# Gate and up products of the first layer in two halves of 256 tokens

## The chip, the cores and the metric

The kernel runs as one program on one core of one Trainium2 chip. The metric is the device time of the program in microseconds (us), here the median of three runs.

## The reference

A stack of two layers with three kinds of token mixing and a gated feed-forward part, followed by a third block with attention, a delta rule and a mixture of experts. There are 512 tokens of width 1024, all in f32. The change touches only the feed-forward part of the two-layer stack, and of it the products with `w_gate_up`, for l = 0:

```
D_MODEL = 1024
SEQ = 512
DEPTH = 2
D_FF = -(-(8 * D_MODEL) // (3 * 256)) * 256      # 2816
...
    for l in range(DEPTH):
...
        x = x + merged @ w_out[l]
        h = _rmsnorm(x, ffn_norm[l])
        gu = h @ w_gate_up[l]
        g, u = jnp.split(gu, 2, axis=-1)
        x = x + (jax.nn.silu(g) * u) @ w_down[l]
```

## The kernel before

Activations lie transposed: features on the 128 partitions, the 512 tokens along the free axis, and 1024 features make 8 chunks. Every large product is made with rounded f32 (the profile writes fp32r where a tile of this type is written, and f32 where it is read). To keep the accuracy of f32, each operand is split into a head (the value rounded) and a rest (what rounding left), and a product is three matmuls: weight head x activation head, weight head x activation rest, weight rest x activation head. `h_head` and `h_rest` are the parts of the normed activations, `flow_head` and `flow_rest` those of the weights. A tile of the program that is neither head nor rest is plain f32, as in lines 659, 2017 and 2657.

A class `Flow` streams the weights. A *piece* is 128 x 1024 weights: a DMA brings it to one of four raw slots, ScalarE rounds it to `flow_head` (line 389), VectorE subtracts to get `flow_rest` (line 400); there are two slots of split pieces. A *unit* is one output tile: up to 24 matmuls (8 slices of 128 x 128 weights, three matmuls each) of 512 columns, accumulated in one bank, written by the generator `tensor_part` (lines 370 to 372). The order of units is that in which the program makes them; what VectorE and ScalarE do for a unit has a due time counted in slices after the unit's end, and the plan sorts by it.

`feed_forward_units` makes, for each of 22 blocks of 128 hidden features, a gate unit and an up unit, so 44 units and 44 pieces a layer. VectorE scales both from the bank (lines 1646 and 1654), ScalarE makes the tanh of the gate (1651), VectorE multiplies (1658, 1660), and the result is split into `ff_head` and `ff_rest` (1664, 1668). The down product with these follows as 8 units of 22 slices. Ahead of the first gate unit stands the product with `w_out`; its result is added to x, and VectorE makes `h_rest` of each chunk (line 1503). The first gate unit waits for `h_rest` chunk by chunk, since the operand of that unit names a mark:

```
head, rest, needs = u.operand(t)
if needs:
    pe.wait_ge(*needs)
```

After the first gate unit two plain f32 matmuls (line 1508) sum the squares for the norm; the norm's root is applied to the products when they leave the bank.

Of the kernel before, what the change touches and what calls it, by code (L numbers as in the profile page):

```python
# [24 lines left out]
P = 128  # L25
# [34 lines left out]
def f32(ap):  # L60
    return ap.bitcast(F32)
# [109 lines left out]
class Mark:  # L171
# [3 lines left out]
    def __init__(self, sems, name, total=0):  # L175
        self.sem, self.total, self.base = sems(name), total, 0
# [30 lines left out]
class Unit:  # L207
# [2 lines left out]

    def __init__(self, bank, columns, operand, dve=(), act=(), after=None, rows=None, turns=None, free=None, ticks=0):
        self.bank, self.columns, self.operand = bank, columns, operand
        self.dve, self.act, self.after = dve, act, after
        self.rows, self.turns, self.free = rows, turns, free
        self.ticks = len(columns) or ticks
        self.start = self.end = self.done = self.turn = 0


# [13 lines left out]
class Flow:  # L234
# [105 lines left out]
    def tensor_part(self):  # L340
        nc, pe, ps = self.nc, self.nc.tensor, self.ps
        seen = -1
        for m, u in enumerate(self.units):
            if u.turns:
                yield u.start
                if self.before[m] is not None and u.free is None:
                    pe.wait_ge(self.emptied, self.before[m])
                u.turns(pe, m).then_inc(self.products, 1)
            for t, (k, c) in enumerate(u.columns):
                yield u.start + t  # L350
                if t == 0 and self.before[m] is not None and u.free is None:
                    pe.wait_ge(self.emptied, self.before[m])
                if t == 0 and u.free is not None:
                    for needs in u.free():
                        pe.wait_ge(*needs)
                if k > seen:
                    seen = k
                    pe.wait_ge(self.rests, k + 1)
# [3 lines that stand above are left out]
                wh, wr = self.parts_of[self.pieces[k].slot]  # L362
                if u.rows:
                    bank, start, stop = u.rows(t)
                    nc.tensor.matmul(ps[bank][:, :], head, wh[:, c:c + S], start=start, stop=False)  # L365
                    nc.tensor.matmul(ps[bank][:, :], head, wr[:, c:c + S], start=False, stop=False)  # L366
                    last = nc.tensor.matmul(ps[bank][:, :], rest, wh[:, c:c + S], start=False, stop=stop)  # L367
                else:
                    start, stop = t == 0, t == len(u.columns) - 1
                    nc.tensor.matmul(ps[u.bank][:, :], wh[:, c:c + P], head, start=start, stop=False)  # L370
                    nc.tensor.matmul(ps[u.bank][:, :], wh[:, c:c + P], rest, start=False, stop=False)  # L371
                    last = nc.tensor.matmul(ps[u.bank][:, :], wr[:, c:c + P], head, start=False, stop=stop)  # L372
                if t == len(u.columns) - 1 or u.columns[t + 1][0] != k:
                    last.then_inc(self.products, 1)
            if u.after:
                u.after(pe)
# [75 lines left out]
def gate_and_split(k, y, sq, rs, gain, eps, gates, yh, yr, half, at, split):  # L452
# [32 lines left out]
    def vector_part():  # L485
# [21 lines left out]
        flow.dve(at(1))  # L507

    return kept, tensor_part, scalar_part, vector_part


def retention(k, l, proj, t0, ticks):
# [67 lines left out]
    def vector_part():  # L580
# [21 lines left out]
        norm_dve()  # L602

    tensor_part()
    scalar_part()
    vector_part()


def fox(k, l, proj, t0, ticks):
# [177 lines left out]
    def scalar_part():  # L787
# [55 lines left out]
        flow.act(loop(n_pairs + 2))  # L843

    tensor_part()
    vector_part()
    scalar_part()
# [671 lines left out]
def normed(k, n):  # L1519

    def operand(first):
        return lambda t: (k.act[0][:, t, :], k.act[1][:, t, :], k.h_rests.at(8 * n + t + 1) if first else None)
    return operand
# [82 lines left out]
def residual_units(k, l, src, chunks, operand, n, gain, more=None, gained=None, prepare=None, then=None):  # L1606


    nc, flow = k.nc, k.flow
    scalar_part, vector_part = norm_steps(k, n, gain)[:2]  # L1610
    for c in range(DC):
        pieces = [(flow.piece(src[c][:, k0 * P:k1 * P]), k0) for k0, k1 in zip(chunks, chunks[1:])]
        columns = [(p, q * P) for (p, k0), k1 in zip(pieces, chunks[1:]) for q in range(k1 - k0)]

        def add(v, m, c=c):
            return nc.vector.tensor_tensor(k.xT[:, c, :], k.xT[:, c, :], k.ps[flow.units[m].bank][:, :], ALU.add)

        def squares(a, m, c=c):
            scalar_part(c, flow.emptied_by(m))
            if gained:  # L1620
                gained(a, m, c)

        def rests(v, m, c=c):
            vector_part(c)
            if prepare and c == 0:
                prepare(v, m)

        k.residual_end = flow.unit(4 + c % 4, columns, operand(c == 0), [(1, add), (4, rests)],
                                   [(2, squares)] + ([(2, more)] if more and c == 0 else []))
        if then:  # L1630
            then(c)


def feed_forward_units(k, l, dram):

    nc, flow = k.nc, k.flow
    n = 2 * l + 1
    operand = normed(k, n)
    _, _, sum_part, root_part = norm_steps(k, n, None)
    for f in range(FC):  # L1640
        q = f % 2

        def scale(v, m, f=f, q=q):
            if f == 0:
                v.wait_ge(*k.roots.at(n + 1))
            return nc.vector.tensor_tensor(k.ff_gate[:, q, :], k.ps[flow.units[m].bank][:, :], k.root[:, :], ALU.mult)

        def squash(a, m, q=q):
            k.tables(EXP_TANH)
            a.wait_ge(*flow.emptied_by(m))  # L1650
            nc.scalar.activation(k.sgf[:, q, :], k.ff_gate[:, q, :], ACT.Tanh, scale=0.5).then_inc(*k.ff_squashed.up())

        def scale_up(v, m, q=q):
            return nc.vector.tensor_tensor(k.ff_up[:, q, :], k.ps[flow.units[m].bank][:, :], k.root[:, :], ALU.mult)

        def silu(v, m, f=f, q=q):
            v.wait_ge(*k.ff_squashed.at(l * FC + f + 1))
            k.dve_chain(nc.vector.scalar_tensor_tensor(k.ff_gate[:, q, :], k.sgf[:, q, :], 1.0, k.ff_gate[:, q, :],
                                                       ALU.add, ALU.mult))
            nc.vector.tensor_tensor(k.ff_up[:, q, :], k.ff_up[:, q, :], k.ff_gate[:, q, :], ALU.mult).then_inc(*k.ff_done.up())  # L1660

        def heads(a, m, f=f, q=q):
            a.wait_ge(*k.ff_done.at(l * FC + f + 1))
            nc.scalar.activation(k.ff_head[:, f, :], k.ff_up[:, q, :], ACT.Copy, scale=0.5).then_inc(*k.ff_heads.up())  # L1664

        def rests(v, m, f=f, q=q):
            v.wait_ge(*k.ff_heads.at(l * FC + f + 1))
            nc.vector.scalar_tensor_tensor(k.ff_rest[:, f, :], k.ff_up[:, q, :], 0.5, f32(k.ff_head[:, f, :]), ALU.mult,
                                           ALU.subtract).then_inc(*k.ff_rests.up())

        gate, up = flow.piece(dram["w_gate_up"][l, 2 * f]), flow.piece(dram["w_gate_up"][l, 2 * f + 1])
        flow.unit(4 + 2 * q, [(gate, c * P) for c in range(DC)], operand(f == 0), [(1 if f else 9, scale)],
                  ([(2, squash)] if f else [(1, root_part), (10, squash)]), after=None if f else sum_part)
        flow.unit(5 + 2 * q, [(up, c * P) for c in range(DC)], operand(False),
                  [(1 if f else 2, scale_up), (3, silu), (6, rests)], [(4, heads)])

    def down(first):
        return lambda t: (k.ff_head[:, t, :], k.ff_rest[:, t, :], k.ff_rests.at(l * FC + t + 1) if first else None)

    def more_tables(a, m):  # L1680
        a.wait_ge(flow.products, flow.units[m].done)
        for dst, src in ((k.w_beta, "w_beta"), (k.table_2a_sb, "tables_2a"), (k.table_2b_sb, "tables_2b"), (k.level_sb, "level_t")):
            a.dma_start(dst[:, :], dram[src]).then_inc(*k.table_2.up(16))

    last = l + 1 == LAYERS
    residual_units(k, l, dram["w_down"][l], (0, 8, 16, FC), down, n + 1,
                   k.param_2("norm_mix") if last else k.param(l + 1, "mix_norm"), more_tables if last else None)
# [1888 lines left out]
```

## Time and profile before

| | us |
|---|---|
| median of three runs | 3169.86 |
| lowest and highest run | 3167.87, 3171.47 |
| span of the profiled execution | 3170.7 |
| PE (TensorE matmuls) busy in it | 2900.4 |
| VectorE (DVE) busy | 1704.2 |
| ScalarE (ACT) busy | 1252.6 |
| gate and up products of the first layer, from their first matmul to the first of the down product | 240.91 |

The profile gives the profiled execution by its span, from the first to the last instruction; a separate device time of that execution is not given. PE stands for the matmuls and PEld for the weight loads that go with them; busy times of matmuls overlap, so the distance between two starts tells more than the length of one.

### The profile page before, as it was taken

To read this page: it belongs to the slowest core of one execution; us is meant where nothing else is said; L and a number is where in the kernel's file an instruction comes from. 1 tells how busy PE (TensorE), PEld (TensorE's weight loads), DVE (VectorE), ACT (ScalarE), POOL (GpSimd) and SP (SyncE) were. 2 spreads that over 40 slices of the span, in tenths; PEclk is the share of its full clock that TensorE was granted. 3 is DMA by queue.
4 is the path that set the end of the run, shared out by engine and by line. 5 is a ranking of instruction groups with operands and counts; after the bars stand their busy time and mean duration, and the time that the engine had idled before them with its cause. 6 is when DMAs were issued, how large, how long until landed. Compare 5 with 4: busy or idle time off the path is not lost.

```text
span 3170.7 us, 35407 instructions
## 1 busy us (share of the span) xinstructions
PE 2900.4 (91%) x13998; PEld 2291.2 (72%) x13998; DVE 1704.2 (54%) x2469; ACT 1252.6 (40%) x1913; POOL 14.8 (0%) x22
## 2 busy tenths in 40 slices
PE   6998899999999987999999999997688799969997
PEld 5566677888886666778888877775477677858885
DVE  3456535555334565355554335456574545459995
ACT  3233233333221342334332224454534434348873
POOL 0000000000000000000000000000000000000000
PEclk9999899999999999999999999998889899989998
DMA  4112113233331112022233321111110112359981
GB/s 162 47 40 63 44 41 93 97 96 100 92 124 62 44 51 63 28 89 88 98 99 114 99 94 54 60 60 47 33 47 28 45 36 87 98 216 370 396 323 53
DMA packets 96180, 307.70 MB, mean 97 GB/s; under 512 B 25744, under 2 KB 31760, under 8 KB 84240
## 3 DMA queue, kind: packets, MB, share of 16 engines
q1 hardware_dynamic: 69056, 284.88, 26.7%
q10 hardware_dynamic: 24368, 11.12, 1.2%
q0 software_dynamic: 2592, 9.44, 0.8%
q8 instruction: 112, 1.84, 0.2%
q14 instruction: 52, 0.43, 0.0%
HBM read 296.49 MB, written 8.91 MB: 96 GB/s over the span
## 4 chain that ended last, share of the span: by engine, by line
PE 77%; DVE 10%; ACT 6%; issue 4%; DMA 1%; ACTq 1%; POOL 0%; POOLq 0%; DVEq 0%
PE bank L370 19%; PE bank L372 18%; PE bank L371 18%; PE bank L365 2%; PE bank L367 2%; PE bank L366 2%; ACT flow_head L389 2%; DVE flow_rest L400 2%; PE bank L1935 1%; DVE dn L1818 1%; PE bank L2532 1%; PE bank L1238 1%; PE bank L1072 1%; PE bank L559 1%; PE bank L2017 0%
## 5 line engine op out<-in xcount | busy, mean ns | idle before, releaser
L400 DVE TENSOR_TENSOR flow_rest<-flow_raw,flow_head 128x1024 fp32r<-128x1024 f32 (+2 forms) x372 | 438.5, 1179 | 940.1 <-ACT flow_head L389 940.0
L370 PE MATMUL bank<-h_head,flow_head 128*128 128x512 f32 x2144 | 898.8, 419 | 34.2 <-DVE flow_rest L400 24.7
L371 PE MATMUL bank<-h_rest,flow_head 128*128 128x512 f32 x2144 | 846.7, 395 | 0.0
L372 PE MATMUL bank<-h_head,flow_rest 128*128 128x512 f32 x2144 | 846.3, 395 | 0.0
L389 ACT ACTIVATE flow_head<-flow_raw 128x1024 fp32r<-128x1024 f32 (+2 forms) x372 | 379.2, 1019 | 724.4 <-PE bank L372 677.2
L370 PEld LDWEIGHTS bank<-h_head,flow_head 128*128 128x128 f32 x2144 | 410.9, 192 | 155.1 <-issue 61.4
L371 PEld LDWEIGHTS bank<-h_rest,flow_head 128*128 128x128 f32 x2144 | 410.5, 191 | 92.0 <-issue 16.5
L372 PEld LDWEIGHTS bank<-h_head,flow_rest 128*128 128x128 f32 x2144 | 408.7, 191 | 89.0
L372 PE MATMUL bank<-ff_head,flow_rest 128*128 128x512 f32 x352 | 137.1, 389 | 0.0
L370 PE MATMUL bank<-ff_head,flow_head 128*128 128x512 f32 x352 | 137.1, 389 | 0.0
L371 PE MATMUL bank<-ff_rest,flow_head 128*128 128x512 f32 x352 | 137.1, 389 | 0.0
L400 DVE TENSOR_TENSOR flow_rest<-ring,flow_head 128x1024 fp32r<-128x1024 f32 x90 | 107.6, 1221 | 20.8 <-ACT flow_head L389 17.9
L400 DVE TENSOR_TENSOR late_rest<-ring,late_head 128x1024 fp32r<-128x1024 f32 x88 | 105.0, 1219 | 2.1 <-ACT late_head L389 0.4
L389 ACT ACTIVATE flow_head<-ring 128x1024 fp32r<-128x1024 f32 x90 | 94.7, 1061 | 22.0 <-PE bank L367 19.8
L389 ACT ACTIVATE late_head<-ring 128x1024 fp32r<-128x1024 f32 x88 | 93.3, 1062 | 18.9 <-PE bank L367 14.1
L370 PE MATMUL bank<-mh,flow_head 128*128 128x512 f32 x192 | 77.8, 405 | 5.9 <-DVE mr L1597 5.4
L1664 ACT ACTIVATE ff_head<-ff_up 128x512 fp32r<-128x512 f32 x44 | 27.8, 633 | 138.1 <-DVE ff_up L1660 138.1
L370 PE MATMUL bank<-yh,flow_head 128*128 128x512 f32 x96 | 43.8, 456 | 36.2 <-DVE sgf L1566 36.2
L371 PE MATMUL bank<-mr,flow_head 128*128 128x512 f32 x192 | 76.5, 398 | 0.0
L372 PE MATMUL bank<-mh,flow_rest 128*128 128x512 f32 x192 | 76.4, 398 | 0.0
L371 PEld LDWEIGHTS bank<-ff_rest,flow_head 128*128 128x128 f32 x352 | 66.1, 188 | 13.8
L372 PEld LDWEIGHTS bank<-ff_head,flow_rest 128*128 128x128 f32 x352 | 66.1, 188 | 13.7
(607 smaller groups left out, 4206.0 us busy)
## 6 DMA issues: line engine op xcount, KB each, us to landing
flow_raw<-in_w_in SPq DMA_DIRECT2D x176, 512.0 KB, 3.4
ring<-in_experts SPq DMA_DIRECT2D x84, 1024.0 KB, 7.3
flow_raw<-in_w_gate_up SPq DMA_DIRECT2D x88, 512.0 KB, 3.4
flow_raw<-in_w_down SPq DMA_DIRECT2D x32, 512.0 KB, 3.5
flow_raw<-in_w_out SPq DMA_DIRECT2D x24, 512.0 KB, 3.5
flow_raw<-in_paths SPq DMA_DIRECT2D x24, 256.0 KB, 2.6
flow_raw<-in_w_down SPq DMA_DIRECT2D x16, 384.0 KB, 3.1
flow_raw<-in_path_b SPq DMA_DIRECT2D x8, 512.0 KB, 3.4
```

What stands on the lines that cost most here:

```text
L365: nc.tensor.matmul(ps[bank][:, :], head, wh[:, c:c + S], start=start, stop=False)
L366: nc.tensor.matmul(ps[bank][:, :], head, wr[:, c:c + S], start=False, stop=False)
L367: last = nc.tensor.matmul(ps[bank][:, :], rest, wh[:, c:c + S], start=False, stop=stop)
L370: nc.tensor.matmul(ps[u.bank][:, :], wh[:, c:c + P], head, start=start, stop=False)
L371: nc.tensor.matmul(ps[u.bank][:, :], wh[:, c:c + P], rest, start=False, stop=False)
L372: last = nc.tensor.matmul(ps[u.bank][:, :], wr[:, c:c + P], head, start=False, stop=stop)
L389: nc.scalar.activation(self.parts_of[p.slot][0][:, 0:p.words], p.raw, ACT.Copy).then_inc(self.heads, 1)
L400: nc.vector.tensor_tensor(self.parts_of[p.slot][1][:, 0:p.words], p.raw, f32(self.parts_of[p.slot][0][:, 0:p.words]), ALU.subtract).then_i ...
L559: nc.tensor.matmul(ps[h // 2][b:b + HD, kt * P:S], v_tok[:, kt, h * HD:(h + 1) * HD], weighted[:, u % 4, 0:S - kt * P], start=kt == 0, sto ...
L1072: last = nc.tensor.matmul(ps[u % 4][:, q * 256:(q + 1) * 256], m[b:b + HD, jn, :], ar[b:b + HD, jn, :, :], start=True, stop=True)
L1238: last = nc.tensor.matmul(BX[c][:, m * P:m * P + n], CT[c][:, m, :], T[c][:, m, 0:n], start=True, stop=True)
L1818: ins = nc.vector.scalar_tensor_tensor(dst, k.pad[:, b, j:j + S], tap[:, j:j + 1], dst, ALU.mult, ALU.add)
```

## The change

In the first layer (l = 0) each matmul of the gate and up units is made as two, over tokens 0 to 255 and 256 to 511, with the same weights and into the two halves of the same bank. Only the first of all clears the bank's state (start), and the signal to the other engines stays on the last.

```diff
-    def __init__(self, bank, columns, operand, dve=(), act=(), after=None, rows=None, turns=None, free=None, ticks=0):
+    def __init__(self, bank, columns, operand, dve=(), act=(), after=None, rows=None, turns=None, free=None, ticks=0,
+                 halves=False):
...
+        self.halves = halves
...
+                elif u.halves:
+                    ends = t == 0, t == len(u.columns) - 1
+                    for w, x, first, done in ((wh, head, ends[0], False), (wh, rest, False, False), (wr, head, False, ends[1])):
+                        for n in range(2):
+                            to = slice(n * 256, n * 256 + 256)
+                            last = nc.tensor.matmul(ps[u.bank][:, to], w[:, c:c + P], x[:, to], start=first and n == 0,
+                                                    stop=done, skip_group_check=True)
...
-                  ([(2, squash)] if f else [(1, root_part), (10, squash)]), after=None if f else sum_part)
+                  ([(2, squash)] if f else [(1, root_part), (10, squash)]), after=None if f else sum_part, halves=l == 0)
         flow.unit(5 + 2 * q, [(up, c * P) for c in range(DC)], operand(False),
-                  [(1 if f else 2, scale_up), (3, silu), (6, rests)], [(4, heads)])
+                  [(1 if f else 2, scale_up), (3, silu), (6, rests)], [(4, heads)], halves=l == 0)
```

On PE, at the end of the last up unit of the first layer, where the down product follows (the numbers behind the names tell banks and buffers apart), there stood before:

```order
L371 MATMUL bank7<-h_rest_51,flow_head_55 128x512
L372 MATMUL bank7<-h_head_50,flow_rest_56 128x512
L370 MATMUL bank7<-h_head_50,flow_head_55 128x512
L371 MATMUL bank7<-h_rest_51,flow_head_55 128x512
L372 MATMUL bank7<-h_head_50,flow_rest_56 128x512
L370 MATMUL bank4<-ff_head_130,flow_head_55 128x512
L371 MATMUL bank4<-ff_rest_131,flow_head_55 128x512
```

And there stands now:

```order
L375 MATMUL bank7<-h_rest_51,flow_head_55 128x256 x2
L375 MATMUL bank7<-h_head_50,flow_rest_56 128x256 x2
L375 MATMUL bank7<-h_head_50,flow_head_55 128x256 x2
L375 MATMUL bank7<-h_rest_51,flow_head_55 128x256 x2
L375 MATMUL bank7<-h_head_50,flow_rest_56 128x256 x2
L379 MATMUL bank4<-ff_head_130,flow_head_55 128x512
L380 MATMUL bank4<-ff_rest_131,flow_head_55 128x512
```

Each matmul has become two neighbours with the same weights, in the place of the old one, and the down product is as it was. In the first gate unit, ahead of the norm sums on PE, the last slice waits for the last chunk of `h_rest`; this is how that place reads now:

```order
L375 MATMUL bank<-h_head,flow_head 128x256 [waits h_rests]
L375 MATMUL bank<-h_head,flow_head 128x256
L375 MATMUL bank<-h_rest,flow_head 128x256 x2
L375 MATMUL bank<-h_head,flow_rest 128x256 x2
L1517 MATMUL bank<-part,base_table 128x512 [waits norm_parts]
```

The wait stands on the first half alone, ahead of all six matmuls of the slice, as it stood ahead of three. On VectorE, ScalarE, GpSimd and SyncE the order of instructions is the same as before.

## Rows read from the trace of the kernel before

**Rows 1.** The page: busy time of PE, and the chain's shares by engine.

```profile
span 3170.7 us, 35407 instructions
...
PE 2900.4 (91%) x13998; PEld 2291.2 (72%) x13998; DVE 1704.2 (54%) x2469; ACT 1252.6 (40%) x1913; POOL 14.8 (0%) x22
...
PE 77%; DVE 10%; ACT 6%; issue 4%; DMA 1%; ACTq 1%; POOL 0%; POOLq 0%; DVEq 0%
```

**Rows 2.** Windows over the first layer's gate and up units.

```profile
core 0: us, PE busy (x) PEld busy (x) DVE busy (x) ACT busy (x) POOL busy (x), PEclk, DMA share, GB/s
567.85:572.61 4.76, 4.76 (x22) 3.75 (x20) 2.71 (x4) 2.31 (x3) 0.00 (x0) 1.00 0.22 61
572.61:575.03 2.42, 2.05 (x7) 1.24 (x7) 0.48 (x1) 0.83 (x1) 0.00 (x0) 1.00 0.28 113
575.03:808.76 233.73, 233.73 (x1032) 193.58 (x1031) 120.29 (x149) 75.73 (x90) 0.00 (x0) 1.00 0.30 96
```

**Rows 3.** Timeline of PE at the end of the first gate unit.

```profile
start us, us, engine line op out<-in xcount [idle before <-releaser]
572.38 0.39 PE L372 MATMUL bank<-h_head,flow_rest 128*128 128x512 f32 x1
573.15 0.50 PE L370 MATMUL bank<-h_head,flow_head 128*128 128x512 f32 x1 [0.37 <-DVE h_rest L1503]
```

**Rows 4.** Timeline of PE and its weight loads inside the stage.

```profile
600.00 0.39 PE L370 MATMUL bank<-h_head,flow_head 128*128 128x512 f32 x1
600.01 0.19 PEld L371 LDWEIGHTS bank<-h_rest,flow_head 128*128 128x128 f32 x1
600.23 0.39 PE L371 MATMUL bank<-h_rest,flow_head 128*128 128x512 f32 x1
600.23 0.19 PEld L372 LDWEIGHTS bank<-h_head,flow_rest 128*128 128x128 f32 x1
600.46 0.39 PE L372 MATMUL bank<-h_head,flow_rest 128*128 128x512 f32 x1
```

**Rows 5.** Groups of instructions in the window 575.03 to 808.76.

```profile
L371 PE MATMUL bank<-h_rest,flow_head 128*128 128x512 f32 x344 | 133.9, 389 | 0.0
...
L370 PEld LDWEIGHTS bank<-h_head,flow_head 128*128 128x128 f32 x343 | 64.4, 188 | 13.3
L371 PEld LDWEIGHTS bank<-h_rest,flow_head 128*128 128x128 f32 x343 | 64.4, 188 | 13.3
L400 DVE TENSOR_TENSOR flow_rest<-flow_raw,flow_head 128x1024 fp32r<-128x1024 f32 x43 | 52.7, 1226 | 97.6 <-ACT flow_head L389 97.6
L389 ACT ACTIVATE flow_head<-flow_raw 128x1024 fp32r<-128x1024 f32 x43 | 45.6, 1060 | 52.1 <-PE bank L372 52.1
```

**Rows 6.** Timeline of PE and a window in a stretch at half clock.

```profile
2215.60 0.63 PE L371 MATMUL bank<-h_rest,flow_head 128*128 128x512 f32 x1
2216.03 0.63 PE L372 MATMUL bank<-h_head,flow_rest 128*128 128x512 f32 x1
...
2214.50:2216.80 2.30, 2.30 (x6) 1.49 (x5) 2.04 (x4) 0.37 (x1) 0.00 (x0) 0.50 0.00 0
```

**Rows 7.** Short plain f32 matmuls: timeline, and lengths by form.

```profile
157.70 0.36 PE L659 MATMUL bank<-fox_lf,base_table 128*128 128x4 f32 x2
157.92 0.36 PE L659 MATMUL bank<-fox_lf,table_b 128*128 128x4 f32 x2
...
2416.25 1.06 PE L2657 MATMUL bank<-ai_t,vn 128*128 128x128 f32 x8
...
L2657 PE MATMUL bank<-ai_t,vn 128*128 128x128 f32 x64 | 8.5, 275 | 0.0
...
L2657 PEld LDWEIGHTS bank<-ai_t,vn 128*128 128x128 f32 x64 | 7.8, 192 | 0.0
```

**Rows 8.** Plain f32 matmuls of 256 columns: timeline and length.

```profile
1918.06 1.99 PE L2017 MATMUL bank<-win,win 64*128 64x256 f32 x8 [0.17 <-DVE win L1972]
...
L2017 PE MATMUL bank<-win,win 64*128 64x256 f32 x64 | 15.9, 390 | 0.2 <-DVE win L1972 0.2
```

**Rows 9.** Timeline of PE in the forget products, loads of 4 columns.

```profile
138.96 0.40 PE L634 MATMUL bank<-h_head,forget_head 128*4 128x512 f32 x1
139.19 0.40 PE L635 MATMUL bank<-h_rest,forget_head 128*4 128x512 f32 x1
139.43 0.39 PE L636 MATMUL bank<-h_head,forget_rest 128*4 128x512 f32 x1
139.65 0.40 PE L634 MATMUL bank<-h_head,forget_head 128*4 128x512 f32 x1
```

**Rows 10.** A window with the densest short matmuls.

```profile
404.65:444.65 40.00, 38.61 (x345) 29.91 (x344) 8.56 (x16) 10.10 (x25) 0.00 (x0) 1.00 0.11 34
```

## Prediction

> **What bounds the kernel now.** I read the page first: TensorE (PE) is busy 91% of the span and carries 77% of the chain that ended last [rows 1]. A share of the whole span settles nothing for one stage, so next comes the table of windows over the first layer's gate and up products [rows 2]. Its third window runs from the first matmul after the norm sums to the first matmul of the down product: PE is busy for all of its 233.73 us, at granted clock 1.00 (2.4 GHz), while VectorE is busy 51% and ScalarE 32% of it, and the DMA engines 30%. So here the end is set by PE's stream alone, and every nanosecond added to a matmul there arrives at the end of the kernel. Only ahead of it is there slack: in the first gate unit PE stands still between its 21st and 22nd matmul, until VectorE's h_rest of the last chunk [rows 3]: the 21st starts at 572.38 and would hand over at 572.61, the 22nd starts at 573.15, so 0.53 us are free.
>
> Busy time per matmul (389 ns) is no price, since matmuls overlap and their ends are modelled. The price is the distance from start to start: 233.73 us over 1031 intervals is 0.2267 us, and the timeline shows the same step by step, each with a weight load of 0.19 us beginning as the matmul before it begins [rows 4]. L371 multiplies with the very slice that L370's load has just brought in, and yet it has a load of its own, as long as the others [rows 5]: nothing is skipped for equal weights.
>
> **What the change costs.** It removes 1056 matmuls of 512 columns (22 x 2 units x 8 slices x 3) and puts 2112 of 256 in their place, with as many weight loads. No other instruction moves, on any engine; waits and signals sit on the same first and last matmuls of a piece. What follows is the price of one matmul of 256 rounded columns with its own full load. No row shows one, so I bound it.
>
> The 0.2267 us have two parts. 512 columns at 2.4 GHz are 0.2133 us; 0.0133 us are left over. At granted clock 0.50 the same triple steps by 0.43 us [rows 6], which is 512 / 1.2 GHz with nothing left over. So the remainder is a limit at its own pace that only shows when the array is fast. Two readings fit 512 columns equally: a fixed 0.0133 us for each matmul, or 1/16 more for each column.
> - Fixed: a half costs 0.1067 + 0.0133 = 0.120 us, a pair 0.240.
> - By the column: a half costs 0.1133, a pair 0.2267 as now.
>
> The load sets a floor. Plain-f32 matmuls of 4 columns, each with a 128-column load, start 0.11 us apart (two in 0.22), and those of 128 columns 0.112 us apart ((1.06 - 0.275) / 7) [rows 7]; their loads last as long as ours. So a load that can't hide behind a longer matmul takes 0.112 us of stream, and a half can't be cheaper than that: lower bound, 0.224 a pair. For the upper bound the nearest row of 256 columns is plain f32 on 64 rows: eight take 1.99 us and one lasts 0.39, so they step by (1.99 - 0.39) / 7 = 0.23 us [rows 8]. That type needs about twice the time for a column, so the row is far; it says that a half costs as much as a whole now, 0.2267, and I bound it there: 1035 x 0.2267 = +235 us.
>
> I take the fixed reading, 0.120. It is nearest to two rows. The forget products, rounded too and with loads of 4 columns in place of 128, step by 0.69 us in three, 0.23 each [rows 9]; so the remainder doesn't shrink with the load, it comes with each matmul. And a plain matmul of 128 columns takes 0.112 us, where 256 column times at 2.4 GHz are 0.1067 (at twice the time for a column): a share of its own that is there in a short one. Nor do the instructions come too slowly: 345 matmuls and 344 loads were taken in 40 us elsewhere [rows 10], 58 ns each, and the halves need one each 60 ns.
>
> The sum. Of 1056 pairs the first 21 lie ahead of the h_rest wait and lose 21 x 0.0133 = 0.28 us, inside the 0.53 us that PE stands there anyway. What hides them is that VectorE's h_rest follows the end of the product before, not these matmuls; without that cover they would cost 0.28 us more. The other 1035 cost 1035 x 0.0133 = **13.8 us**. The halved stage makes all that feeds it later by less than it needs: the cast on ScalarE waits for PE's last use of a slot [rows 5], and its two steps of 1.06 and 1.23 us stand against a piece of 5.4 us that becomes 5.8. VectorE and ScalarE gain slack, transfers too; nothing is late next. Behind the stage everything moves by 13.8 us.
>
> The profiled execution spans 3170.7 us, 0.8 us over the median 3169.86, inside the spread of the three runs; no other time of that execution is given. I add to the median: 3169.86 + 13.8 = **3183.7 us**, +0.44%. A measurement of this kernel can't tell changes under about 0.2% (6.3 us) from none; that line lies at a half of 0.1164 us above, and 0.1103 us below.
>
> **Rivals.**
> 1. *Not slower: the remainder goes with the columns.* Then a half costs 0.1133, just over the load's floor of 0.112, and the time is 3169.9; at the floor it is 1035 x (0.224 - 0.2267) = -2.8, 3167.1. For it: no step of the stage deviates, and a feed a sixteenth too slow would look exactly so. Against it: the forget rows, where the steps are 0.23, 0.24 and 0.22 us though the columns are the same. It decides from 0.1164 us a half downward.
> 2. *Slower, with load and stream in each other's way.* The load, 0.112 us of stream, fills nearly the whole of a 0.120 us half, where before it left half of the time free. The two longer steps of the forget rows, 0.235 on the mean, show what a bad meeting costs against 0.2267. With that 0.0083 us more on each half: 1035 x (0.2567 - 0.2267) = +31, 3201. Against it: the plain rows at 0.112, where load and stream are equally long and still overlap.
> 3. *A load that doesn't hide behind a short matmul.* If a half has to wait for the recorded 0.19 us of its load, a pair costs 0.376 and the sum is 1035 x 0.149 = +155, 3324; at the upper bound it is +235, 3404. Against both: the plain rows again.
> 4. *Faster.* If the remainder vanishes for short matmuls, as it does at half clock, and rounded loads stream faster than plain ones, a half costs its columns alone, 0.1067, and the sum is 1035 x (0.2133 - 0.2267) = -13.8, 3156. Against it: the floor of 0.112.
>
> The Trainium skill's page "TensorE: Matmul & The Clock Gate", section "Back-to-back issue gap", speaks for the fourth: it gives an isolated matmul N/2.4 + 2.5 ns, by which a half costs 109.2 ns and the sum is an estimated -8.6 us. The trace disagrees with it where it can be tested: 226.7 ns at 512 columns against the page's 215.8.
>
> The same section speaks for the second and third: in a stream of loads and matmuls both set the spacing, 81 ns at 128 columns and 131 at 512. A straight line through these, an estimate, gives 98 at 256, so a pair costs 64 ns more than a whole and the sum would be +67 us. Its 131 is not what this trace shows either (226.7), so I give it no more weight than the rows give the two rivals.
>
> **How the numbers follow.** Fixed remainder 0.48; by the column or at the floor 0.24; load and stream in conflict 0.14; a load that doesn't hide 0.10; faster 0.04. The prediction is the first, 3183.7; its own range is 3180 to 3188, from the rounding of the steps and the spread of the runs. The range that holds the time 8 times in 10 takes in rivals 1 and 2 as well (0.86 with the forecast): 3167 to 3203. Leaving out the tenth at 3324 and above keeps it narrow. Slower by over 0.2%: 0.48 + 0.14 + 0.10 = 0.72; within 0.2%: 0.24; faster: 0.04.
>
> **What would show it.** In the window from the norm sums to the down product, 2064 matmuls (of units 1 to 43) at a step of 0.120 us and a length of 247.5 us instead of 233.7, with PE still without idle time; each with its own load. A length of 233.7 shows rival 1, about 265 rival 2, some 388 or more rival 3, under 228 rival 4. The wait for h_rest should shrink from 0.53 to about 0.25 us, and the stages after it should keep their lengths. Wrong would be above all that the remainder belongs to the matmul and not to its columns: this one choice moves the forecast from slower to no change.

## The result, and the profile after

The changed kernel takes 3189.43 us (median of four runs, 3187.48 to 3190.06) against 3170.66 for the kernel before on the same chip: 1.0056 times as long, 95% interval 1.0044 to 1.0069. That is 18.8 us more where 13.8 were forecast (3189.43 where 3183.7 was; 0.8 of that distance lies in the kernel before, 3170.66 in place of 3169.86). In the page of the changed kernel the span has grown by 17.6 us and the matmuls by 1056; the halves stand under line 375 in place of lines 370 to 372 [rows 1]:

```profile
span 3188.3 us, 37519 instructions
...
PE 2917.1 (91%) x15054; PEld 2347.2 (74%) x15054; DVE 1704.5 (53%) x2469; ACT 1252.8 (39%) x1913; POOL 14.8 (0%) x22
...
L375 PE MATMUL bank<-h_rest,flow_head 128*128 128x256 f32 x704 | 141.8, 283 | 0.0
```

The windows of the changed kernel over the same places as [rows 2] (first gate unit up to the wait, the rest of it with the norm sums, the other 43 units; columns as there):

```profile
567.91:572.94 5.03, 5.03 (x43) 4.98 (x41) 2.98 (x4) 2.30 (x3) 0.00 (x0) 1.00 0.31 82
572.94:575.12 2.18, 2.08 (x13) 1.44 (x12) 0.21 (x1) 0.84 (x1) 0.00 (x0) 1.00 0.21 85
575.12:822.55 247.43, 247.43 (x2064) 247.43 (x2063) 120.30 (x149) 75.88 (x90) 0.00 (x0) 1.00 0.30 92
```

The third window is 247.43 us long where it was 233.73, so it has grown by 13.7; PE is busy without a gap as before, VectorE and ScalarE have the same work as before. The two windows ahead of it last 7.21 us together where they lasted 7.18. The weight loads now cover the third window too: 247.43 us in place of 193.58. 247.43 us over 2062 steps is 0.1200 us a half, to the fourth digit the columns at 2.4 GHz plus 0.0133. The timeline inside it, to be held against [rows 4]:

```profile
599.83 0.40 PE L375 MATMUL bank<-h_head,flow_rest 128*128 128x256 f32 x2
599.83 0.19 PEld L375 LDWEIGHTS bank<-h_head,flow_rest 128*128 128x128 f32 x1
599.95 0.31 PEld L375 LDWEIGHTS bank<-h_head,flow_head 128*128 128x128 f32 x2
600.07 0.40 PE L375 MATMUL bank<-h_head,flow_head 128*128 128x256 f32 x2
600.31 0.40 PE L375 MATMUL bank<-h_rest,flow_head 128*128 128x256 f32 x2
```

Each row of PE is a pair, and pairs follow at 0.24 us. A row of loads marked x2 lasts 0.31 us, which is one load of 0.19 and a step of 0.12: the loads overlap each other now, and none is left out. The groups of this window, for [rows 5], have as many loads as matmuls, each 192 ns long:

```profile
L375 PE MATMUL bank<-h_head,flow_rest 128*128 128x256 f32 x688 | 138.6, 283 | 0.0
...
L375 PEld LDWEIGHTS bank<-h_head,flow_rest 128*128 128x128 f32 x688 | 107.3, 192 | 0.0
```

And the timeline at the wait for the last chunk of h_rest, for [rows 3]: the last pair ahead of it starts at 572.70 and hands over at 572.94, the next starts at 573.21, so 0.27 us of the free time are left of 0.53:

```profile
572.70 0.40 PE L375 MATMUL bank<-h_head,flow_rest 128*128 128x256 f32 x2
573.21 0.50 PE L375 MATMUL bank<-h_head,flow_head 128*128 128x256 f32 x2
```

So the stage did what was forecast. Some 5 us of the 18.8 lie elsewhere. The experiments ask two things: what the step of 0.120 us is made of, and where the rest comes from.

### The profile page after: what moved, and what is told of

It reads as the page before. It is cut to its first block, busy times and chain, and to the rows that moved or that the text cites. A ratio compares the mean times of both kernels' runs of the same rounds, so it can differ in the third digit from the quotient of the medians.

```text
span 3188.3 us, 37519 instructions
## 1 busy us (share of the span) xinstructions
PE 2917.1 (91%) x15054; PEld 2347.2 (74%) x15054; DVE 1704.5 (53%) x2469; ACT 1252.8 (39%) x1913; POOL 14.8 (0%) x22
## 4 chain that ended last, share of the span: by engine, by line
PE 77%; DVE 10%; ACT 6%; issue 4%; DMA 2%; ACTq 1%; POOL 0%; POOLq 0%; DVEq 0%
PE bank L379 16%; PE bank L380 15%; PE bank L381 15%; PE bank L375 8%; PE bank L367 2%; PE bank L369 2%; PE bank L368 2%; ACT flow_head L398 2%; DVE flow_rest L409 2%; PE bank L1944 1%; DMA h_rows<-tokens 1%; DVE dn L1827 1%; PE bank L1247 1%; PE bank L2541 1%; PE bank L1081 1%
## 5 line engine op out<-in xcount | busy, mean ns | idle before, releaser
L379 PE MATMUL bank<-h_head,flow_head 128*128 128x512 f32 x1792 | 761.2, 425 | 35.2 <-DVE flow_rest L409 24.7
L380 PE MATMUL bank<-h_rest,flow_head 128*128 128x512 f32 x1792 | 709.9, 396 | 0.0
L381 PE MATMUL bank<-h_head,flow_rest 128*128 128x512 f32 x1792 | 708.7, 395 | 0.0
L379 PEld LDWEIGHTS bank<-h_head,flow_head 128*128 128x128 f32 x1792 | 344.8, 192 | 142.1 <-issue 60.9
L380 PEld LDWEIGHTS bank<-h_rest,flow_head 128*128 128x128 f32 x1792 | 344.7, 192 | 78.2 <-issue 16.0
L381 PEld LDWEIGHTS bank<-h_head,flow_rest 128*128 128x128 f32 x1792 | 343.0, 191 | 75.6
L375 PE MATMUL bank<-h_head,flow_head 128*128 128x256 f32 x704 | 142.3, 284 | 0.1
L375 PE MATMUL bank<-h_rest,flow_head 128*128 128x256 f32 x704 | 141.8, 283 | 0.0
L375 PE MATMUL bank<-h_head,flow_rest 128*128 128x256 f32 x704 | 141.8, 283 | 0.0
L375 PEld LDWEIGHTS bank<-h_head,flow_head 128*128 128x128 f32 x704 | 109.9, 192 | 0.9 <-issue 0.5
L375 PEld LDWEIGHTS bank<-h_head,flow_rest 128*128 128x128 f32 x704 | 109.8, 192 | 0.0
L375 PEld LDWEIGHTS bank<-h_rest,flow_head 128*128 128x128 f32 x704 | 109.8, 192 | 0.0
```

The lines of the kernel that those rows point to most:

```text
L375: last = nc.tensor.matmul(ps[u.bank][:, to], w[:, c:c + P], x[:, to], start=first and n == 0, stop=done, skip_group_check=True)
```

## The experiments

Theory A: a matmul of rounded f32 takes its columns at 2.4 GHz and 0.0133 us beside them, and no step is under the load's 0.112 us. Theory B: the 0.120 us are the pace of a rounded load, and the halves are already bound by it. For the rest: it is what later stages make of any shift, or it belongs to the halves.

**Quarters.** Four matmuls of 128 columns in place of two of 256.

```diff
-                        for n in range(2):
-                            to = slice(n * 256, n * 256 + 256)
+                        for n in range(4):
+                            to = slice(n * 128, n * 128 + 128)
```

> Four matmuls of 128 columns in place of one of 512, first layer, with a 128-column load each. Theory A (0.0133 us fixed beside the columns; the load a floor of 0.112 us): columns and share would be 0.0667, so the load binds and the step is 0.112 us; a whole becomes 0.446, the stage after the norm sums 461 us, the time about 227 us above before. Theory B (a rounded load takes 0.120 us and already binds the halves): the step is 0.120 as for halves, the stage 495 us, the time about 262 us above before.

Measured: 3408.47 us in one run, 238 us above before. The window of the 43 units in its trace:

```profile
579.42:1039.93 460.51, 460.51 (x4126) 460.51 (x4126) 120.23 (x149) 75.55 (x90) 0.00 (x0) 1.00 0.16 50
```

460.51 us over 4124 steps is 0.1117 us: the load's floor of [rows 7], for rounded weights as for plain ones. The stage has grown by 226.8 us, as Theory A has it; another 4.8 lie in the first gate unit, whose quarters no longer hide at the wait, and some 6 of this one run lie outside the stage. Theory B falls, since a load can follow a load in less than 0.120 us. Halves are bound by their columns and the share, quarters by their loads.

**Uneven cut.** 384 and 128 columns.

```diff
-                            to = slice(n * 256, n * 256 + 256)
+                            to = slice(n * 384, 384 + n * 128)
```

> Each whole cut into 384 and 128 columns in place of 256 and 256, first layer. With a fixed share alone, the sum of a pair would be the same as for halves, 0.1733 + 0.0667 = 0.240 us, and the stage 247.5 us. With the load as a floor of 0.112 under each matmul by itself, the 128 columns can't hide the load behind them: 0.1733 + 0.112 = 0.285 us a pair, the stage after the norm sums some 294 us, 60 us more than before.

Measured: 3240.68 us in one run, 69.7 above before; the window of its 43 units:

```profile
575.31:870.87 295.56, 295.56 (x2065) 295.56 (x2063) 120.26 (x149) 75.71 (x90) 0.00 (x0) 1.00 0.25 77
```

A pair costs 295.56 / 1031 = 0.2867 us, against 0.285 expected with the floor and 0.240 without it. The same columns, matmuls and loads as in halves cost 48 us more (295.56 - 247.43). That is what comes out if a load hides only behind the one matmul ahead of it: 0.160 + 0.0133 for 384 columns, and the load's 0.1117 in place of the 128 columns' 0.0667. The stage accounts for 61.8 of the 69.7 us; most of the others lie outside it, in a single run.

**2-byte operands, whole and halved.** Heads and rests of the weights and activations of these products are written as bf16, into the same memory. The diff for the activations; the weights' slots are treated alike. This changes the computation: the operands are kept less exactly, and the result loses accuracy.

```diff
-        nc.scalar.activation(k.act[0][:, c, :], k.xT[:, c, :], ACT.Copy, scale=gain[:, c:c + 1]).then_inc(*k.h_heads.up())
+        nc.scalar.activation((k.act_short if n == 1 else k.act)[0][:, c, :], k.xT[:, c, :], ACT.Copy, scale=gain[:, c:c + 1]).then_inc(*k.h_heads.up())
...
+    k.act_short = [nc.alloc_sbuf_tensor_at(n, [P, DC, 2 * S], B16, offset=o)[:, :, 0:S] for n, o in zip(("short_h", "short_hr"), ACT_AT)]
```

> The kernel before, with heads and rests of weights and activations in the gate and up products of the first layer kept as bf16 (2 bytes) in place of rounded f32 (4 bytes); products, counts and columns stay, the accuracy falls. If the share of 0.0133 us comes from moving 4-byte columns, the step falls from 0.2267 to 0.2133 to 0.216, the stage from 233.7 to 220 to 223 us and the time by 11 to 14 us. If every matmul with a load of its own pays it, whatever the type, the step stays at 0.2267 and so does the time.

> The same with halves of 256 columns. If the share belongs to 4-byte columns, the step is 0.107 to 0.112 us (the load's floor for 4 bytes, perhaps less for 2), a pair 0.214 to 0.224 and the stage 220 to 231 us: halving then costs 8 us or less against the whole of the same type. If every matmul pays it, the step is 0.120 and the stage 247.5 us as in the changed kernel.

Measured: whole 3159.45 us, 0.9957 of before (0.9944 to 0.9970), 11.5 us less; halved 3167.20 us, 0.9984 (0.9976 to 0.9993), 3.8 less. The window of the whole kind, and then its timeline:

```profile
571.58:793.92 222.34, 222.34 (x1032) 100.77 (x1031) 120.24 (x149) 75.47 (x90) 0.00 (x0) 1.00 0.31 101
```

```profile
700.22 0.38 PE L373 MATMUL bank<-short_h,short_head 128*128 128x512 bf16 x1
700.22 0.10 PEld L374 LDWEIGHTS bank<-short_hr,short_head 128*128 128x128 bf16 x1
700.44 0.38 PE L374 MATMUL bank<-short_hr,short_head 128*128 128x512 bf16 x1
```

The window of the halved kind:

```profile
574.38:799.40 225.02, 225.02 (x2064) 201.62 (x2062) 120.20 (x149) 75.47 (x90) 0.00 (x0) 1.00 0.33 100
```

The steps are 222.34 / 1031 = 0.2157 and 225.02 / 2062 = 0.1091 us: 0.0023 and 0.0025 above the columns. So the 0.0133 goes with the rounded f32 operands, and halving costs 2.7 us in the stage where bf16 ones are used, against 13.7. (The two totals differ by 7.7 us, so here too some 5 us lie outside the stage.) The loads are shorter here too (0.10 us in place of 0.19), which these two kernels can't separate from the columns; the forget rows can, where loads of 4 columns, 0.09 us long, left the step at 0.23 [rows 9]. Whether it is the 4 bytes or something else in the rounded type is not shown, nor whether the share belongs to the matmul or to the load that comes with each. The whole kind is faster than both kernels of this study, at the price named above.

**Delay without halves.** The kernel before, with 61 first matmuls made twice in the same 43 units (`again` is 1 or 2 in each of them).

```diff
+                    for _ in range(u.again if t == 0 else 0):
+                        nc.tensor.matmul(ps[u.bank][:, :], wh[:, c:c + P], head, start=True, stop=True)
                     nc.tensor.matmul(ps[u.bank][:, :], wh[:, c:c + P], head, start=start, stop=False)
```

> The kernel before, with whole matmuls, and 61 of the first matmuls of its gate and up units (first layer, after the norm sums) made twice; the second clears the bank again, so the result stays. 61 x 0.2267 = 13.8 us of the same engine in the same stage, with no halved matmul. If the surplus of some 5 us comes from what later stages make of any such shift, the distance to before is that of the changed kernel, 17 to 20 us; if it comes from the halves, it is 13.8 us (ratio 1.0044).

Beside it ran the changed kernel again:

> The changed kernel once more, to narrow its distance to the kernel before. The stage's part is known from the two traces: the window from the norm sums to the down product grows by 13.8 us. If nothing else belongs to the change, the distance is 13.8 us (ratio 1.0044); if the surplus of the first comparison is real, it is 17 to 20 us (ratio 1.0054 to 1.0063).

Measured: changed kernel 3188.63 us, 1.0052 (1.0038 to 1.0066), 18.1 us above before; delay 3189.63 us, 1.0056 (1.0042 to 1.0070), 19.1 above. The delay's window, in which 60 of the 61 lie (the first stands just ahead of it), is as long as that of the halves to 0.1 us:

```profile
571.32:818.65 247.33, 247.33 (x1093) 204.79 (x1092) 120.24 (x149) 75.58 (x89) 0.00 (x0) 1.00 0.29 91
```

The same 13.8 us put there with whole matmuls give the same total, well inside the intervals. So nothing here makes the rest belong to the halves.

**Halves in both layers.** The line of the gate units; that of the up units is treated alike.

```diff
-                  ([(2, squash)] if f else [(1, root_part), (10, squash)]), after=None if f else sum_part, halves=l == 0)
+                  ([(2, squash)] if f else [(1, root_part), (10, squash)]), after=None if f else sum_part, halves=True)
```

> Halves in the gate and up units of both layers. Fixed share per matmul: the second layer's stage steps by 0.120 us as well and grows by 13.8 us, so 27.6 us over before in the two stages (ratio 1.0087). If the surplus goes with every halved stage, 36 to 39 us (ratio 1.0115 to 1.0125); if it is one shift's doing, some 33 us or less.

Measured: 3201.56 us, 1.0099 (1.0083 to 1.0114), 31.0 us above before, and 12.9 above the changed kernel measured beside it. Both windows of 43 units:

```profile
570.49:817.92 247.43, 247.43 (x2064) 247.43 (x2063) 120.27 (x149) 75.87 (x90) 0.00 (x0) 1.00 0.29 92
1484.85:1732.28 247.43, 247.43 (x2065) 247.43 (x2063) 120.26 (x149) 75.87 (x90) 0.00 (x0) 1.00 0.30 92
```

The second halved stage costs its own 13.7 us, and the 12.9 us show no second surplus.

**Other delays, and the kernel before again.** 16, 30 and 122 matmuls made twice, and a second trace of before. The edits differ from the delay's only in the counts.

> The kernel before with 16 first matmuls made twice in place of 61: 16 x 0.2267 = 3.6 us of delay in the same stage. If the surplus of some 4 us behind the stage is there for any shift, the distance to before is 7 to 8 us (ratio 1.0022 to 1.0025); if it grows with the shift, some 4.7 us; if it depends on where in time the later stages fall, it may be anything from 2 to 9 us.

> 30 first matmuls made twice, 6.8 us of delay in the stage. With nothing else the distance to before is 6.8 us (ratio 1.0021); with the surplus that the shifts of 13.8 and 27.6 us showed, 11 us (1.0034).

> 122 first matmuls made twice, 27.7 us of delay. With nothing else the distance is 27.7 us (ratio 1.0087), with the surplus 32 us (1.0100), as with halves in both layers.

> The kernel before once more, for a second trace of it. If what lies behind the stage is longer after any shift, its stretch from the second layer's down product to the last matmul is 1452 us as in the first trace, where the shifted kernels have 1456 to 1459; if that first trace was a short one by chance, it is 1455 to 1458 here too, and the ratio 1.000.

| delay in the stage | above before, us | ratio, interval |
|---|---|---|
| 0 (before again) | 0.2 | 1.0003 (0.9994 to 1.0011) |
| 3.6 us | 3.0 | 1.0007 (0.9999 to 1.0016) |
| 6.8 us | 8.1 | 1.0025 (1.0016 to 1.0035) |
| 13.8 us (61) | 19.1 | 1.0056 (1.0042 to 1.0070) |
| 27.7 us | 30.2 | 1.0100 (1.0085 to 1.0114) |

The rest is -0.6, 1.3, 5.3 and 2.5 us: not the same for any shift, and not growing with it. The intervals are 5 to 9 us wide, so a single rest isn't sure; the changed kernel, its repetition and the delay of the same length show 5.1, 4.4 and 5.3, and these three speak together. One place where traces differ is the delta rule of the third block. Five windows over the same instructions of it follow, in this order: the kernel before, the changed kernel, the delay of 13.8 us, the delay of 27.7 us, and the kernel before again.

```profile
2322.70:2607.82 285.12, 236.63 (x1442) 197.44 (x1441) 154.72 (x286) 112.82 (x179) 0.00 (x0) 0.91 0.14 39
```

```profile
2336.36:2624.36 288.00, 237.98 (x1443) 198.97 (x1441) 154.80 (x286) 112.93 (x179) 0.00 (x0) 0.92 0.14 38
```

```profile
2334.13:2621.84 287.71, 239.14 (x1443) 199.80 (x1442) 154.72 (x286) 112.93 (x179) 0.00 (x0) 0.91 0.14 38
```

```profile
2343.52:2628.66 285.14, 236.64 (x1442) 197.30 (x1441) 154.59 (x286) 112.88 (x179) 0.00 (x0) 0.91 0.13 39
```

```profile
2318.92:2603.98 285.06, 236.63 (x1443) 197.42 (x1442) 154.64 (x286) 112.83 (x179) 0.00 (x0) 0.91 0.13 39
```

The same work takes 285.1 us in three of these traces and about 288 in the two that are shifted by 13.8 us. The size of the shift doesn't decide it: the longest delay gives the short length again, and in the other traces the delay of 3.6 us has 288.2, that of 6.8 us 284.7, the changed kernel's repetition 288.5 and the whole bf16 kernel 287.7. On the mean of the window the granted clock is alike, 0.91 or 0.92; what differs is where in this work PE runs at half clock. Ahead of one place PE stands still for 13 us, until VectorE's `inv_tt`, and starts again at granted clock 0.50 (1.2 GHz). Two windows of 24 matmuls each follow, the first right behind that wait and the second some 120 us later; first in the kernel before:

```profile
2362.07 2.32 PE L2519 MATMUL bank<-base_table,inv_tt 128*128 128x128 f32 x8 [12.87 <-DVE inv_tt L2567]
...
2364.61:2368.44 3.83, 3.83 (x25) 3.43 (x24) 2.16 (x3) 1.73 (x3) 0.00 (x0) 0.92 0.46 130
2488.22:2491.39 3.17, 3.17 (x25) 2.86 (x24) 2.48 (x7) 1.03 (x2) 0.00 (x0) 1.00 0.02 5
```

And the same instructions with the delay of 13.8 us:

```profile
2373.62 2.32 PE L2523 MATMUL bank<-base_table,inv_tt 128*128 128x128 f32 x8 [12.97 <-DVE inv_tt L2571]
...
2376.16:2381.52 5.36, 5.36 (x26) 4.59 (x24) 2.16 (x3) 1.72 (x3) 0.00 (x0) 0.63 0.28 98
2500.39:2504.73 4.34, 4.34 (x24) 3.88 (x24) 2.57 (x7) 1.16 (x2) 0.00 (x0) 0.70 0.00 0
```

The first window is 1.5 us longer at a mean granted clock of 0.63 in place of 0.92, the second 1.2 us at 0.70 in place of 1.00; in the changed kernel the first takes 4.93 us at 0.70. Part of this is made up in between. So in these traces the longer delta rule is half-clock time that falls on more matmuls; why the full clock returns later after one wait than after the other isn't shown.

This doesn't settle the 5 us. It is 2.6 to 3.4 us at most, each trace is one execution, and the lengths don't go with the medians: the delay of 3.6 us has the long one and no rest (-0.6), that of 27.7 us the short one and a rest of 2.5. Two later stages differ even between the two traces of the kernel before: 76.5 and 78.9 us at granted clock 0.80 and 0.78, and 77.5 and 73.9 at 0.91 and 0.95. Which stages make up the rest remains open.

## Why the prediction was right

- **What bounds the stage.** Right: PE without a gap before and after, and what its steps grew by arrived behind the stage. (The third window of [rows 2] begins with the second matmul after the norm sums, at 575.03, and not with the first; the step stays the same.) VectorE, ScalarE and the transfers changed nothing, and the instructions came at one each 60 ns.
- **The price of a half.** Right in size and in mechanism: 0.1200 us measured in 2062 steps against 0.120. The choice between a share for each matmul and a share for each column was the point on which the forecast turned, and neither row that was given for it decides it. The forget rows have 512 columns like the rest, so they only show that the remainder doesn't shrink with the load. The 0.112 us of a plain matmul of 128 columns was read twice, as the load's floor and as columns with a share; the quarters, where the columns and the share would be 0.0667 and the step is 0.1117, fit the floor. So this choice, at a chance of 0.48, was in part luck, and only the halves themselves settled it. The first rival (0.1133) would have left the stage at 233.7 us.
- **The load as a floor.** Right, and sharper than assumed: 0.112 taken from plain rows, 0.1117 measured in the quarters with rounded loads. In halves it stays under the step. The second rival, load and stream in each other's way, did not appear: the window's 2062 steps come out at the columns and the share, with nothing on top, though loads cover all of it. The third rival's wait for the recorded 0.19 us appears nowhere: even where the matmul is shorter than the load, in the quarters, the pace is 0.1117.
- **The free time at the wait.** Right: 0.27 us left where about 0.25 was expected.
- **"Behind the stage everything moves by 13.8 us."** This is the step that was too small: 18.8 us measured (18.1 in the repetition). 13.7 of it is the stage. The stages behind did not keep their lengths, as the prediction had them: the remaining 4 to 5 us come also with a delay of the same length that has no halves in it, so they are not a price of the halves; the prediction put nothing for them. Why shifts of 3.6, 6.8 and 27.7 us bring -0.6, 1.3 and 2.5 is open. By this the measured time lies above the forecast's own range of 3180 to 3188 and inside the wide one, 3167 to 3203.
- **The Trainium skill's two spacings.** The isolated gap of the Trainium skill's page "TensorE: Matmul & The Clock Gate", section "Back-to-back issue gap", N/2.4 + 2.5 ns, would have made the halves 109.2 ns. The bf16 kernels agree with it (215.7 and 109.1 ns), the rounded f32 of this kernel doesn't (226.7 and 120.0). The other spacing that the prediction took from that section of the Trainium skill, with an estimate of +67 us, appears in no run here: the stage grew by 13.7.

## What to carry to other kernels

Take a matmul's price from the distance between starts, split it into columns over the clock and a remainder, and ask of the remainder whether it comes with the column or with the instruction; a row of the same type with fewer columns decides it. In this kernel rounded f32 paid 0.0133 us for each matmul, at 256 columns as at 512, so whole matmuls of 512 were the cheapest where PE is the bound; and a matmul of 128 columns cost the pace of its load, 0.1117 us. When a measured distance exceeds the stage's own growth, put a plain delay of that size in the same place before blaming the change.

## What the runs showed of the hardware that was not expected

- bf16 operands step by 0.2157 us at 512 columns and 0.1091 at 256, so even a whole rounded matmul gives away 0.011 us against 2 bytes.
- A load lasts 0.19 us in the profile (0.10 in bf16), but loads of 4 bytes follow each other at 0.1117 us; the recorded length is not the pace.
- A matmul of 128 columns behind one of 384: the pair costs 0.0467 us more than two of 256 do together (0.2867 against 0.2400), with the same columns and as many loads.
- The same delta-rule work takes about 285 us in some traces and about 288 in others; the same 24 matmuls take 3.83 us at a mean granted clock of 0.92 and 5.36 at 0.63.
